# Expert layers of a two-block transformer on one core: the last rows gathered in PSUM, squares by halves, stores by quarters, and TensorE's overflow branch ahead of the last down products with a prefetch hint

## The chip, the cores and the metric

The kernel runs on one NeuronCore of a Trainium2 chip. The metric is the device time of one execution in microseconds (us). The engines are TensorE (PE; its weight loads are PEld), VectorE (DVE), ScalarE (ACT), GpSimd (POOL) and SyncE (SP), which issues most DMAs.

## What is computed

256 tokens of width 1024 go through a first block (gated delta rule beside dilated attention, then a gated feed-forward net) and a second block of two layers. Each layer of the second block is modulated by a conditioning vector:

```python
for i in range(DEPTH_2):                       # two layers
    mod = silu_c @ ada_w[i] + ada_b[i]
    sh1, sc1, g1, sh2, sc2, g2 = [m[:, None, :] for m in jnp.split(mod, 6, axis=-1)]
    h = rms_norm(x, norm_mix_g[i]) * (1.0 + sc1) + sh1
    y = diff_attention(h, ...) if i % N_MIXERS == 0 else chunked_attention(h, ...)
    x = x + g1 * y
    h = rms_norm(x, norm_ffn_g[i]) * (1.0 + sc2) + sh2
    x = x + g2 * grouped_moe(h, ...)           # 16 experts of width 512, top 2 per token
```

In `grouped_moe` every token has two experts, and `out = sum over e of gates[:, e] * ((silu(t @ w_gate[e]) * (t @ w_up[e])) @ w_down[e])`. Everything is float32.

## The kernel before

**Rows and precision.** The residual `x` stays in SBUF as two blocks of 128 tokens (t = 0, 1), each 1024 columns wide; a half is 512 columns. Large products are made of three faster ones from split operands: ACT writes the high part (`split_hi`, L656, `whi`; `shift_hi`, L882, `a_hi`), DVE subtracts it from the raw value for the low part (`split_lo`, L660, `wlo`; L896, `a_lo`), and TensorE multiplies (L670).

**Experts.** A layer takes its 16 experts as 8 pairs, 64 token slots for each expert. The weights of a pair arrive as 12 loads of 1 MB in a ring of 17 places plus two that are used once: loads 0 to 3 gate, 4 to 7 up (`pair_up`, L1268), 8 to 11 down (`pair_down`, L1278). SP issues each load when the count of used loads (`e_used`) has passed the one that held its place. In `pair_pe`, TensorE does the gate and up products into banks 0 and 1, DVE multiplies (L1517), TensorE transposes (L1341), DVE copies (L1520), TensorE scatters the previous pair's rows back to their tokens (`scatter_pe`, L670: the 0/1 matrix `sel_t` times `o_hi` and `o_lo`, four pieces n = 2 t + half), and DVE adds each piece to `x` (`scatter_dve`, L1502). For an even pair the four pieces share banks 0 and 1, so pieces 2 and 3 wait for the adds of 0 and 1. Then `sel_t` of this pair is transposed (L1312) and the down products fill banks 4 and 5.

**The end of a layer.** The last pair has its own code. `last_down_pe` makes half 0 and then half 1. For each half DVE scales the rows by the gates (`out_rows`, L1466, into `o_f`), ACT rounds them (`out_hi`, L1406), DVE makes the low part (L1471), TensorE scatters both tokens' pieces (`last_scatter_pe`, L670), and DVE adds the four pieces in the order (0, 2, 1, 3) (`last_scatter_dve`, L1502). The semaphore `x_done` counts these adds.

**The overflow branch.** If an expert has more than 64 tokens, further rounds follow. Every engine loads a flag (`value_load`, L2314 on TensorE, L2574 on ACT, L3084 on DVE) and jumps over the code of these rounds when it is zero, as it is with these inputs (the branch itself is L2315, L2575, L3085). On all engines this stands after the layer's last work.

**Layer 1's start.** ACT splits the first two weight units, then squares `x` by rows of 1024 with the sum in `sm` (`norm_sums`, L777), takes the root (L746), and splits two more units. DVE has split the same two units and inverts the roots (L795); it scales two identity matrices by them (`norm_apply`, L803); TensorE transposes and scales `x` with these in one product (`turn_pe`, L841, four banks, 16 products that show as 32 records). `shift_dve` adds the modulation bank by bank (L891), ACT and DVE split (L882, L896), and TensorE starts the q, k, v products (L670) once the first `a_lo` and `wlo` are there.

**The output.** SP waits for `x_done` and stores block 0 once three of the last four adds are done and block 1 after the fourth (L1812, 512 KB each), then waits for both.

**Order.** Nothing is scheduled automatically: each engine runs its block as written, in program order, and semaphores are the only ties.

## Time and profile before

| quantity | value |
| --- | --- |
| runs | 1143.25, 1143.96, 1144.32 us, median 1143.96 |
| profiled execution, own time | 1146.16 us |
| its span | 1144.3 us |
| TensorE clock granted, mean | 0.996 |
| busy PE / PEld / DVE / ACT / POOL | 96% / 65% / 53% / 37% / 9% |
| share of the chain that ended last | PE 82%, DVE 8%, DMA 5%, ACT 3% |
| end of layer 0's experts | 774 us (last down product), layer 1's first q, k, v product 788 us |
| layer 1's experts | 925 to 1139 us, then the stores to 1144 us |

The profile is of one execution. Busy PE is no measure of use, since its records overlap. A row that ends in `<-` and a name gives the idle time ahead of the instruction and what ended it. PEldq, ACTq, DVEq and SPq rows are instructions of an engine's sequencer. Times inside the profile count from the span's start.

### The profile page before, as it was taken

Reading aid. Unit: us, or ns where it says so; the run is one execution under the profiler, and the core shown is the slowest. Engines: PE = TensorE matmul, PEld = TensorE weight load, DVE = VectorE, ACT = ScalarE, POOL = GpSimd, SP = SyncE. Lnnn points to the kernel's source line nnn. Section 1 sums busy time; section 2 is a strip of 40 time slices with the busy share of each in tenths; the row PEclk is TensorE's granted clock in tenths of the full one; section 3 lists DMA queues with packets and bytes.
Section 4 is the critical chain, followed back from the end, with each engine's and each line's share of the span. In section 5 each row is a group of like instructions: output and inputs, shape, how many; then the busy total and the mean of one; then the engine's idle time right before and its main releaser. Section 6 shows DMA issues by size and latency. Waiting matters only on the chain.

```text
span 1144.3 us, 17406 instructions
## 1 busy us (share of the span) xinstructions
...
## 2 busy tenths in 40 slices
...
GB/s 292 300 250 273 217 314 148 258 345 213 323 329 318 241 259 320 184 266 140 402 384 409 409 409 409 409 405 225 175 294 225 246 363 410 409 409 409 409 409 239
DMA packets 165262, 356.14 MB, mean 311 GB/s; under 512 B 10936, under 2 KB 79800, under 8 KB 165056
## 3 DMA queue, kind: packets, MB, share of 16 engines
...
q14 instruction: 28, 0.23, 0.1%
...
## 4 chain that ended last, share of the span: by engine, by line
PE 82%; DVE 8%; DMA 5%; ACT 3%; issue 1%; POOL 0%; SPq 0%; POOLq 0%; DVEq 0%; ACTq 0%
PE bank L670 40%; PE bank L1268 17%; PE bank L1278 10%; DMA row<-in_moe_w_up 3%; PE bank L1237 3%; PE bank L595 2%; DMA ering<-in_ada_w 1%; PE bank L841 1%; PE bank L975 1%; DVE wlo L660 1%; PE bank L2071 1%; PE bank L1341 1%; PE bank L1006 1%; ACT whi L656 1%; DVE a_lo L872 1%
## 5 line engine op out<-in xcount | busy, mean ns | idle before, releaser
L660 DVE TENSOR_TENSOR wlo<-wraw,whi 128x1024 fp32r<-128x1024 f32 x150 | 179.2, 1222 | 58.6 <-ACT whi L656 57.9
L656 ACT ACTIVATE whi<-wraw 128x1024 fp32r<-128x1024 f32 x150 | 153.8, 1053 | 56.7 <-PE bank L670 47.8
L670 PE MATMUL bank<-a_hi,whi 128*128 128x256 f32 x512 | 146.3, 286 | 0.4 <-DVE a_lo L872 0.2
L670 PE MATMUL bank<-a_lo,whi 128*128 128x256 f32 x512 | 144.8, 283 | 0.0
L670 PE MATMUL bank<-a_hi,wlo 128*128 128x256 f32 x512 | 144.8, 283 | 0.0
L1268 PE MATMUL bank<-ering,work 128*64 128x512 f32 x544 | 121.5, 594 | 2.8 <-DMA ering<-in_moe_w_up 2.3
L1517 DVE TENSOR_TENSOR work<-work,bank 128x512 f32<-128x512 f32 x16 | 11.0, 688 | 189.3 <-PE bank L1268 189.3
L1406 ACT ACTIVATE o_hi<-work 128x512 fp32r<-128x512 f32 x32 | 20.2, 630 | 228.8 <-DVE work L1466 228.4
L670 PE MATMUL bank<-whi,a_hi 128*128 128x512 f32 x256 | 104.1, 407 | 0.8 <-DVE wlo L660 0.8
L670 PEld LDWEIGHTS bank<-a_hi,whi 128*128 128x128 f32 x512 | 98.0, 191 | 9.4 <-issue 7.4
L670 PE MATMUL bank<-whi,a_lo 128*128 128x512 f32 x256 | 99.9, 390 | 0.0
L670 PE MATMUL bank<-wlo,a_hi 128*128 128x512 f32 x256 | 99.9, 390 | 0.0
L670 PEld LDWEIGHTS bank<-a_lo,whi 128*128 128x128 f32 x512 | 98.1, 192 | 0.7
L670 PEld LDWEIGHTS bank<-a_hi,wlo 128*128 128x128 f32 x512 | 98.1, 192 | 0.0
L1268 PEld LDWEIGHTS bank<-ering,work 128*64 128x64 f32 x544 | 38.4, 137 | 79.2 <-issue 74.1
L1466 DVE SCALAR_TENSOR_TENSOR work<-bank,sm,mrow 128x512 f32<-128x512 f32 x32 | 22.7, 748 | 87.4 <-PE bank L1278 87.4
L670 PEld LDWEIGHTS bank<-whi,a_hi 128*128 128x128 f32 x256 | 48.1, 188 | 16.4 <-issue 6.5
L1394 ACT ACTIVATE work<-bank,mcol 128x256 f32<-128x256 f32 x64 | 31.8, 561 | 70.5 <-PE bank L1237 70.5
L670 PEld LDWEIGHTS bank<-whi,a_lo 128*128 128x128 f32 x256 | 48.1, 188 | 10.3
L670 PEld LDWEIGHTS bank<-wlo,a_hi 128*128 128x128 f32 x256 | 48.2, 188 | 8.8 <-issue 0.2
L1278 PE MATMUL bank<-ering,work 128*64 128x512 f32 x224 | 50.1, 595 | 0.0
L1502 DVE TENSOR_TENSOR x_res<-x_res,bank 128x512 f32<-128x512 f32 x64 | 40.3, 682 | 8.9 <-PE bank L670 8.9
...
## 6 DMA issues: line engine op xcount, KB each, us to landing
...
```

What stands on the lines that cost most here:

```text
L595: mm = nc.tensor.matmul(psum[ADA_BANK[g]][32 * q:32 * q + 32, :], silc[:, k, :], ada_part(n, q // 2)[:, (q % 2) * HALF:(q % 2 + 1) * HALF] ...
L656: nc.scalar.activation(w_hi(c), wraw[:, c % RING, :], ACT.Copy).then_inc(w_hi_done, 1)
L660: nc.vector.tensor_tensor(w_lo(u[0]), wraw[:, u[0] % RING, :], w_hi(u[0]).bitcast(F32), ALU.subtract).then_inc(w_lo_done, 1)
L670: mm = nc.tensor.matmul(out_ap, l, r, start=first and n == 0, stop=last and n == len(terms) - 1)
L841: tr = nc.tensor.matmul(dst, v, hn[:, t, 0:P], start=True, stop=True)
L1237: mm = nc.tensor.matmul(bank[:, kk * S:kk * S + cols], part[:, t, pair_cols(2 * b + kk)], sel[:, t, 0:cols // PAIR_SLOTS, :], start=n == 1 ...
L1268: mm = nc.tensor.matmul(bank[rows, :], x_e[:, k, rows], quarter(r, e, kk), start=first and kk == 0, stop=last and kk == 1)
L1278: mm = nc.tensor.matmul(psum[4 + half][rows, :], hid_t[:, m % 4, rows], quarter(r, e, half), start=first, stop=last)
L1394: ins = nc.scalar.activation(xe[:, :, k, :], gather_bank(g, b)[:, kk * S:(kk + 1) * S].rearrange("p (a c) -> p a c", a=2), ACT.Identity, b ...
L1406: nc.scalar.activation(o_hi[:, cols], o_f[:, cols], ACT.Copy).then_inc(e_o_hi, 1)
L1466: return nc.vector.scalar_tensor_tensor(out=o_f[:, cols], in0=psum[4 + half][:, :], scalar=sm[:, M_GS:M_GS + 1], in1=mrow[:, 1, cols], op0 ...
L1502: return nc.vector.tensor_tensor(xs, xs, scatter_bank(p, n)[:, :], ALU.add)
```

## The change

**Banks hold the rows.** For the second half of the columns, TensorE copies `x` into banks 6 and 7 by an identity product (`rows_into_banks`, after the second up load of the last pair). The scatters of pairs 6 and 7 for that half then accumulate onto it, so DVE adds only half 0 of both. The last pair's half 1 skips the rounding: one float32 product of `sel_t` and `o_f` for each token block instead of two split ones. DVE copies banks 6 and 7 into `x`.

**Squares by halves.** ACT squares half 0 from `x`, folds its mean and epsilon into a bias, squares half 1 straight from the banks, and takes two roots with that bias (`norm_sums_of_halves`). In layer 0, DVE's copies to `x` wait for ACT's squares of the same bank. ACT splits one unit instead of two ahead of the squares and three behind; DVE splits none ahead, and units 0 to 3 between the steps of `shift_dve`.

**Branches.** On TensorE the overflow branch moves ahead of `last_down_pe`, with a prefetch hint for it behind the second gate load of the last pair; ACT and DVE branch ahead of their last steps. The code that is jumped over changes (for TensorE one loop instead of three, and a first part that does pair 7's own work).

**Stores by quarters.** Four stores of 256 KB, two by SP (block 0) and two by ACT (block 1), each as soon as its quarter of `x` is done.

**Beside.** Ten filler products (`BUSY_NEXT`) stand ahead of layer 1's turn. One conditioning bundle (42) is loaded at the start of the feed-forward net into another place, and POOL waits for `mod_rows` there.

```diff
+LAST_TWO = (PAIRS - 2, PAIRS - 1)
+BUSY_NEXT = 10
-ADA_TAIL = [0, 1, 2, 0, 1, 2, 11, 12, 14, 15, 13, 16, 2, 13, 16, 2]
+ADA_TAIL = [0, 1, 2, 0, 1, 2, 11, 12, 14, 15, 17, 16, 2, 13, 16, 2]
+ADA_EARLY = 42
...
+        def store_quarter(eng, n):
+            rows_, cols = slice(n % T * P, (n % T + 1) * P), slice(n // T * HALF, (n // T + 1) * HALF)
+            eng.wait_ge(x_done, X_AT["moe", 1] - X_W + n + 1)
+            eng.dma_start(out[0, rows_, cols], x[:, n % T, cols]).then_inc(x_rows, 16)
...
+        def norm_sums_of_halves(act):
+            for t in range(T):
+                act.wait_ge(x_done, X_AT["moe", 0] - X_W + t + 1)
+                nc.scalar.activation(hn[:, t, 0:HALF], x[:, t, 0:HALF], ACT.Square,
+                                     accum_out=sm[:, M_MS + t:M_MS + t + 1]).then_inc(nrm_sq, 1)
+            act.wait_ge(nrm_sq, 2 * 5 + 2)
+            nc.scalar.activation(sm[:, M_MS:M_MS + T], sm[:, M_MS:M_MS + T], ACT.Identity, bias=sm[:, M_EPS:M_EPS + 1],
+                                 scale=1.0 / D).then_inc(nrm_sq, 1)
+            for t in range(T):
+                act.wait_ge(e_sct, 4 * PAIRS - T + t + 1)
+                nc.scalar.activation(hn[:, t, HALF:D], psum[6 + t][:, :], ACT.Square,
+                                     accum_out=sm[:, M_SS + t:M_SS + t + 1]).then_inc(nrm_sq, 1)
+            act.wait_ge(nrm_sq, 2 * 5 + 5)
+            for t in range(T):
+                ins = nc.scalar.activation(sm[:, M_RS + t:M_RS + t + 1], sm[:, M_SS + t:M_SS + t + 1], ACT.Sqrt,
+                                           bias=sm[:, M_MS + t:M_MS + t + 1], scale=1.0 / D)
+            ins.then_inc(nrm_rs, 1)
...
+            on_rows = p in LAST_TWO and half == 1
             return products(scatter_bank(p, n)[:, :], [(sel_t[:, t, :], part[:, half * HALF:(half + 1) * HALF])
-                                                       for part in (o_hi, o_lo)], True, True)
+                                                       for part in (o_hi, o_lo)], not on_rows, not on_rows)
+        def rows_into_banks():
+            for t in range(T):
+                mm = nc.tensor.matmul(psum[6 + t][:, :], ident, x[:, t, HALF:D], start=True, stop=False)
+            return mm
...
+                    if p == PAIRS - 1 and kind == 0 and j == 1:
+                        branch_ahead.append(pe.mark_branch_hint_location())
+                    if p == PAIRS - 1 and kind == 1 and j == 1:
+                        pe.wait_ge(x_done, X_AT["wo", l] + X_W * (PAIRS - 2))
+                        rows_into_banks()
...
-            for half in range(2):
-                pe.wait_ge(e_o_lo, 2 * q + half + 1)
-                for t in range(T):
-                    scatter_mm(PAIRS - 1, 2 * t + half).then_inc(e_sct, 1)
+            pe.wait_ge(x_done, X_AT["moe", l] - X_W)
+            pe.wait_ge(e_o_lo, split_rows(l, PAIRS - 1, 0))
+            for t in range(T):
+                scatter_mm(PAIRS - 1, 2 * t).then_inc(e_sct, 1)
+            pe.wait_ge(e_o, 2 * (q + 1))
+            for t in range(T):
+                nc.tensor.matmul(psum[6 + t][:, :], sel_t[:, t, :].bitcast(F32), o_f[:, HALF:D], start=False,
+                                 stop=True).then_inc(e_sct, 1)
...
-            for t in range(T):
-                sp.wait_ge(x_done, X_AT["moe", 1] - (T - 1 - t))
-                sp.dma_start(out[0, t * P:(t + 1) * P, :], x[:, t, :]).then_inc(x_rows, 16)
-            sp.wait_ge(x_rows, 16 * (T + 1))
+            for n in range(0, 2 * T, 2):
+                store_quarter(sp, n)
+            sp.wait_ge(x_rows, 16 * (2 * T + 1))
...
+                if l == 1:
+                    busy(psum[2], BUSY_NEXT)
                 pe.wait_ge(x_done, X_AT["ffn"] if l == 0 else X_AT["moe", 0])
...
+                over = pe.value_load(ints[0:1, 0:1], min_val=0, max_val=1)
+                pe.br_cond(over > 0, f"over{l}", f"over{l}_end").branch_hint(branch_ahead[l])
+                with nc.body(f"over{l}", valid_engines=[pe.engine]):
+                    over_begin_pe(pe, l)
...
+                nc.switch_bb(f"over{l}_end")
+                last_down_pe(pe, l)
                 last_scatter_pe(pe, l)
-                over = pe.value_load(ints[0:1, 0:1], min_val=0, max_val=1)
-                with pe.If(over > 0):
...
+            for n in range(1, 2 * T, 2):
+                store_quarter(act, n)
...
-                shift_dve(dve, 3 + 3 * l, mcol[:, l, 0:8], mcol[:, l, 8:16])
+                shift_dve(dve, 3 + 3 * l, mcol[:, l, 0:8], mcol[:, l, 8:16],
+                          lambda b: splits(U_QKV[1] + b + 1) if l == 1 and b < 4 else None)
...
-                last_out_dve(dve, l)
-                last_scatter_dve(dve, l)
...
+                last_out_dve(dve, l)
+                last_scatter_dve(dve, l)
```

TensorE in layer 0's last pair before, from the second pieces of pair 6's scatter (L670) over the transposes of `sel_t` (L1312) to the first down products (L1278):

```order
L670 MATMUL bank0<-o_hi_82,sel_t_80 128x512 [waits x_done]
L670 MATMUL bank0<-o_lo_81,sel_t_80 128x512
L670 MATMUL bank1<-o_hi_82,sel_t_80 128x512 [waits x_done]
L670 MATMUL bank1<-o_lo_81,sel_t_80 128x512
L1312 MATMUL bank3<-con_68,work_76 128x128 [waits e_sel_t,e_sel_g]
L1312 MATMUL bank3<-con_68,work_76 128x128
L1278 MATMUL bank4<-last_place_77,work_76 64x512 [waits e_in5,e_o,e_hid_t]
L1278 MATMUL bank4<-grow0_74,work_76 64x512
```

TensorE in the same stretch now, with the flag's load and the branch behind the transposes; L1620 is the first row of the code that is jumped over:

```order
L681 MATMUL bank1<-o_hi_82,sel_t_80 128x512
L681 MATMUL bank1<-o_lo_81,sel_t_80 128x512
L681 MATMUL bank7<-o_hi_82,sel_t_80 128x512
L681 MATMUL bank7<-o_lo_81,sel_t_80 128x512
L1355 MATMUL bank3<-con_68,work_76 128x128 [waits e_sel_t,e_sel_g]
L1355 MATMUL bank3<-con_68,work_76 128x128
L2421 TENSOR_LOAD ints_61 [waits e_o,e_hid_t]
L2421 ISA x2
L2422 COMPARE_AND_BRANCH
L1620 MATMUL bank6<-x_res_66,con_68 64x512 x2
L1620 MATMUL bank7<-x_res_66,con_68 64x512 x2
```

The two waits for `x_done` are gone, the pieces of half 1 go to banks 6 and 7, and the flag's load and the branch stand where the down products followed at once.

TensorE at the end of layer 0 before, from the last scatter to the branch:

```order
L670 MATMUL bank0<-o_hi_82,sel_t_80 128x512 [waits e_o_lo,e_sel_t]
L670 MATMUL bank0<-o_lo_81,sel_t_80 128x512
L670 MATMUL bank6<-o_hi_82,sel_t_80 128x512
L670 MATMUL bank6<-o_lo_81,sel_t_80 128x512
L670 MATMUL bank1<-o_hi_82,sel_t_80 128x512 [waits e_o_lo]
L670 MATMUL bank1<-o_lo_81,sel_t_80 128x512
L670 MATMUL bank7<-o_hi_82,sel_t_80 128x512
L670 MATMUL bank7<-o_lo_81,sel_t_80 128x512
L2314 TENSOR_LOAD ints_61
L2314 ISA x2
L2315 COMPARE_AND_BRANCH
```

TensorE there now, from the last scatter over the fillers (L1275) to the first product of layer 1's turn (L870):

```order
L681 MATMUL bank0<-o_hi_82,sel_t_80 128x512 [waits e_o_lo,x_done,e_sel_t]
L681 MATMUL bank0<-o_lo_81,sel_t_80 128x512
L681 MATMUL bank1<-o_hi_82,sel_t_80 128x512
L681 MATMUL bank1<-o_lo_81,sel_t_80 128x512
L1437 MATMUL bank6<-work_76,sel_t_80 128x512 [waits e_o]
L1437 MATMUL bank7<-work_76,sel_t_80 128x512
L1275 MATMUL bank2<-con_68 128x128 x10
L870 MATMUL bank4<-hn_67,x_res_66 128x128 [waits hn_done,x_done]
```

Half 1 waits for `e_o`, DVE's scaled rows, where it waited for `e_o_lo`; it is one product for each bank; ten fillers stand ahead of the turn, and the branch is gone from here.

DVE before, from the scaling of the last pair's half 1 to the branch:

```order
L1466 SCALAR_TENSOR_TENSOR work<-bank,sm,mrow 128x512 [waits e_used]
L1471 TENSOR_TENSOR o_lo<-work,o_hi 128x512 [waits e_o_hi]
L1502 TENSOR_TENSOR x_res<-x_res,bank 128x512 [waits e_sct] x4
L3084 TENSOR_LOAD ints [waits table_done]
L3084 ISA x2
```

DVE before, behind the branch, from the splits of two weight units (L660) to the modulation of the second bank (L891):

```order
L660 TENSOR_TENSOR wlo<-wraw,whi 128x1024 [waits w_hi_done] x2
L795 RECIPROCAL sm<-sm 128x2 [waits nrm_rs]
L803 TENSOR_SCALAR hn<-con,sm 128x128 [waits nrm_inv]
L803 TENSOR_SCALAR hn<-con,sm 128x128
L891 TENSOR_SCALAR work<-bank,mcol 128x256 [waits tr_done]
L891 TENSOR_SCALAR work<-bank,mcol 128x256
L891 TENSOR_SCALAR work<-bank,mcol 128x256 [waits tr_done]
L891 TENSOR_SCALAR work<-bank,mcol 128x256
```

DVE now, from the scaling of half 1 (L1519) to the splits (L671):

```order
L1519 SCALAR_TENSOR_TENSOR work<-bank,sm,mrow 128x512 [waits e_used]
L1556 TENSOR_TENSOR x_res<-x_res,bank 128x512 [waits e_sct] x2
L1565 COPY x_res<-bank 128x512 [waits nrm_sq] x2
L824 RECIPROCAL sm<-sm 128x2 [waits nrm_rs]
L832 TENSOR_SCALAR hn<-con,sm 128x128 [waits nrm_inv]
L832 TENSOR_SCALAR hn<-con,sm 128x128
L920 TENSOR_SCALAR work<-bank,mcol 128x256 [waits tr_done]
L920 TENSOR_SCALAR work<-bank,mcol 128x256
L920 TENSOR_SCALAR work<-bank,mcol 128x256 [waits tr_done]
L920 TENSOR_SCALAR work<-bank,mcol 128x256
L925 TENSOR_TENSOR a_lo<-work,a_hi 128x512 [waits a_hi_done]
L671 TENSOR_TENSOR wlo<-wraw,whi 128x1024 [waits w_hi_done] x2
```

The low part of the rounding, two of the four adds and the branch are gone, two copies from the banks wait for ACT's squares (`nrm_sq`), and the splits moved from ahead of the reciprocal to behind the first `a_lo`; the third and fourth split follow the second and third `a_lo`.

## Rows read from the trace of the kernel before

**Rows 1.** View of the chain that ended last, layer 0's end; start us, us, what

```profile
774.27 0.76 DVE work L1466
...
777.50 1.89 ACT whi L656 x2
779.39 2.09 ACT hn L777 x4
...
781.51 0.31 ACT sm L746
...
782.04 0.49 DVE hn L803 x2
...
782.67 5.59 PE bank L841 x32
788.25 11.77 PE bank L670 x51
```

**Rows 2.** Timeline of DVE; start us, us, what, [idle before <-releaser]

```profile
789.47 1.00 DVE L891 TENSOR_SCALAR work<-bank,mcol 128x256 f32<-128x256 f32 x2
...
1137.11 2.47 DVE L1502 TENSOR_TENSOR x_res<-x_res,bank 128x512 f32<-128x512 f32 x4
```

**Rows 3.** Timeline of PE and SP, layer 1's last pair and stores

```profile
1118.96 1.94 PE L1268 MATMUL bank<-he_raw,work 128*64 128x512 f32 x8 [0.62 <-DMA he_raw<-in_moe_w_up]
1121.53 0.64 PE L1268 MATMUL bank<-con,work 128*64 128x512 f32 x1 [0.63 <-DMA row<-in_moe_w_up]
...
1126.89 0.19 PEld L670 LDWEIGHTS bank<-o_hi,sel_t 128*128 128x128 f32 x1 [0.30 <-DVE x_res L1502]
...
1127.77 0.64 PE L1278 MATMUL bank<-last_place,work 128*64 128x512 f32 x1
...
1130.49 0.20 PEld L1278 LDWEIGHTS bank<-work 128*64 128x64 f32 x4 [0.81 <-DMA work<-in_moe_w_down]
...
1131.40 0.59 PE L1278 MATMUL bank<-last_place,work 128*64 128x512 f32 x1
...
1134.94 0.50 PE L670 MATMUL bank<-o_hi,sel_t 128*128 128x512 f32 x1
...
1139.02 1.83 SPq L1812 DMA_DIRECT2D out_x<-x_res  x2
```

**Rows 4.** The sequencers' branches and flag load; min/median/max ns, starts

```profile
L2315 PEldq COMPARE_BRANCH  x2: 3557/3628/3700, 777.3 to 1137.9; - x2
...
L2193 PEldq COMPARE_BRANCH  x9: 76/208/239, 254.9 to 390.9; - x9
...
L2314 PEldq TENSOR_LOAD <-ints x2: 315/398/482, 776.5 to 1137.3; - x2
```

**Rows 5.** Timeline, layer 0's start (the same turn there)

```profile
419.21 3.84 PE L841 MATMUL bank<-hn,x_res 128*128 128x128 f32 x32
...
422.23 0.68 DVE L896 TENSOR_TENSOR a_lo<-work,a_hi 128x512 fp32r<-128x512 f32 x1
```

**Rows 6.** Stretches; us, PE, PEld, DVE, ACT, POOL busy, clock, DMA share, GB/s

```profile
778.00:780.00 2.00, 0.00 (x0) 0.00 (x0) 1.66 (x3) 2.00 (x3) 0.00 (x0) 0.89 0.08 25
780.00:782.00 2.00, 0.00 (x0) 0.00 (x0) 1.66 (x3) 1.97 (x6) 0.00 (x0) 0.50 0.10 9
...
786.00:788.00 2.00, 2.00 (x18) 2.00 (x17) 1.54 (x4) 0.98 (x2) 2.00 (x5) 0.90 0.78 184
...
1060.00:1100.00 40.00, 39.21 (x202) 17.88 (x200) 10.66 (x19) 6.42 (x12) 0.00 (x0) 1.00 1.03 409
```

**Rows 7.** Durations of one operation, ns min/median/max

```profile
L660 DVE TENSOR_TENSOR wlo<-wraw,whi x150: 1190/1221/1228, 10.2 to 843.5; 128x1024 fp32r<-128x1024 f32 x150
...
L1406 ACT ACTIVATE o_hi<-work x32: 629/630/636, 591.4 to 1135.8; 128x512 fp32r<-128x512 f32 x32
```

**Rows 8.** Landing of the output's stores and of 128 KB loads

```profile
DMA to landing us min/median/max: 3.4/3.8/4.3
...
work<-rel_rows SPq DMA_DIRECT2D x16, 128.0 KB, 3.5
```

149 lines of the change are left out of this document (102 added, 47 removed).

## The prediction, made before the changed kernel had run

> **What bounds the kernel now.** I read the chain that ended last first: it is TensorE for 82% of the span, so time can only be won where TensorE waits for something else on it. The change touches two such places. At layer 0's end [rows 1], between the last down product and layer 1's first q, k, v product at 788.25, the chain runs through DVE's scaling (774.27), ACT's splits and squares (777.50 to 781.5), the roots, DVE's identities and TensorE's turn. The reader is to see that TensorE idles there, and that the turn itself, at 5.59, is longer than the same turn at layer 0's start, 3.84 [rows 5]: the granted clock was 0.50 of full speed in 780 to 782 and 0.90 in 786 to 788 [rows 6], so it began at 1.2 GHz and ended at 2.4. At the end of the program, DVE's four adds take 2.47 [rows 2], and the stores follow. Between these places layer 1 is TensorE's: whatever comes earlier at 788 comes earlier at 925. Layer 1's expert loads are saturated (409 GB/s, DMA share 1.03 in 1060 to 1100 [rows 6]), but each is released by TensorE's count of used loads, so the whole stream shifts with TensorE.
>
> **Part 1, the last pair up to the down products.** TensorE gains two identity products of 512 columns in float32. They show as four records; a 512-column float32 record takes 0.44 (eight steps from 1131.40 to 1134.94 [rows 3]), so 1.8. They stand between up loads 5 and 6. A load needs TensorE for four steps, 1.76, and loads come every 2.57 (1118.96 to 1121.53 [rows 3]); so 0.8 is free ahead of load 6 and 0.8 ahead of load 7, and about 0.2 is late at the end. The scatter of pair 6 loses its two waits for DVE, one of which is the 0.30 at 1126.89 [rows 3]; I put the gain at 0.8 to 1.0, so the down products could start near 1127.0 instead of 1127.77. That gives nothing by itself: the weight load at 1130.49 waited 0.81 for the last down load, and half 0 can't end before 1130.49 + 0.88 = 1131.4, which is where it ends now (half 1 starts at 1131.40). What it gives is room: eight steps (3.5) ahead of 1131.4 allow a start at 1127.9, so **0.9 is free** for what the change puts there, the flag's load and the branch. DVE drops two adds per layer there and gains its own branch; both lie beside the down products.
>
> **Part 2, the branch.** The sequencer's load of the flag takes 0.32 to 0.48, and TensorE's branch over the overflow code took 3.56 and 3.70; the loop's backward branch took 0.08 to 0.24, nine times [rows 4]. Both long ones are hidden now: in layer 0 the turn waits for DVE until 782.67, and in layer 1 nothing follows. The change puts them on the path. With a hint that works I take the price of the short ones: 0.4 for the flag, some 0.2 for the comparison (an estimate) and 0.2 for the branch, all in the 0.9 that is free, hence 0. The bounds are 0 and, unhinted, 3.7 less what is free; that end is a rival below. The Trainium skill (Runtime: NRT & Kernel Launch, Instruction fetch mechanics) says that a taken branch whose target isn't in the engine's window of two pages must fetch the target first; by that rule the trace agrees with the long and the short rows, and an unhinted branch costs here what the rival says.
>
> **Part 3, layer 0's end to layer 1's first product**, in before's times. DVE scales half 1 until 775.03 [rows 1]. TensorE needs no rounding and runs its two float32 products in 4 x 0.44: banks 6 and 7 are done at about 776.2 and 777.1. DVE adds half 0 at 0.62 each (2.47 / 4 [rows 2]), until 775.7 and 776.4. ACT splits one unit (0.95 [rows 1]) at 774.3, then squares. A square of 1024 columns is 1.04 (2.09 for two [rows 1]); half of it costs between 0.52 (in proportion) and 0.81 (a 512-column pass of ACT, 0.63 [rows 7], plus a read of the sum that I put at 0.18 at most); I take 0.65, nearer the pass. So 775.8, 776.4, 777.1, the bias to 777.4, the bank squares to 778.7, the roots to 779.1 (0.31 [rows 1] and a second, overlapped). DVE's second copy, 0.7, starts at 778.7 and holds the reciprocal until 779.4. From the root's end to the turn it is 0.85 now (781.82 to 782.67 [rows 1]); with the copy in the way the turn starts at **780.2 instead of 782.67**, and at 780.8 with the dear squares. The fillers, 20 records, keep TensorE busy from 777.1 to about 779.4, so the idle time ahead of the turn is near 1 us, where it now is 5; I take the full clock, and the turn's 3.84 [rows 5].
> The first q, k, v product then waits for DVE: the first `a_lo` is there 3.7 after the turn's start (419.21 to 422.91 [rows 5]), and now a split of 1.19 to 1.22 [rows 7] follows, 4.9 in all: 785.1 against 788.25, a gain of 3.1. Behind that DVE needs 1.0 to modulate a bank [rows 2], 0.7 for `a_lo` and 1.2 for a split, 2.9 per unit, where TensorE needs 12 x 0.23 (11.77 for 51 [rows 1]) = 2.8. It loses 0.1 to 0.2 in each of two units, 0.25. That is 2.85, or 2.2 with the dear squares; **I take 2.6**. Low end: dear squares and a turn that again takes 5.6, with the split behind it: 780.8 + 5.6 + 1.2 = 787.6 and 0.25, a gain of 0.4. High end 3.1.
>
> **Part 4, the output.** Layer 1's scaled half 1 is ready 360.8 later, 1135.8. The products end at 1136.95 and 1137.8, DVE adds until 1137.1 and copies until 1137.8 and 1138.45. The last store is issued at 1138.5; now it is at 1139.6, when the fourth add ends (1137.11 + 2.47 [rows 2]): 1.1 earlier. Then the bytes: the two stores of 512 KB land in 3.4 and 4.3, the second behind the first, and loads of 128 KB took 3.5 [rows 8]. The last quarter has 256 KB ahead of it that was issued 0.65 earlier, which at 409 GB/s is just gone. Alone it is 3.4 less 0.64 for half the bytes, 2.8; as dear as the small loads it is 3.5. I take 3.1, a gain of 1.2 on 4.3. Together **2.3**, between 0.9 (landing still 4.3, DVE 0.2 late) and 3.0. The Trainium skill (DMA: Bandwidth & Descriptors, Anatomy of one DMA) puts a transfer at 2.0 and bytes / 436 GB/s, estimated 2.6 for a quarter; the 3.4 for 512 KB is above its 3.2, and the gain would be 2.8.
>
> **Part 5, beside.** Bundle 42 goes out ahead of the feed-forward net instead of behind it, POOL waits for `mod_rows` there with the copies of the bias rows queued behind, which wait for the net's steps anyway, and the last expert place waits for the bundle, long used by then. At layer 0's start TensorE runs bundles and fillers in unchanged order up to 419.21 [rows 5]; a MB less in flight there could bring it 0.2, a MB more ahead of the net could cost as much; I take 0.
>
> **Sum.** 2.6 + 2.3 = 4.9. The profiled execution took 1146.16 (span 1144.3), which would be 1141.3; it lies 2.2 above the median of the runs, 1143.96, from which the forecast is **1139.1**. The bounds of the parts, 1.3 to 6.1, make 1137.9 to 1142.7.
>
> **Rivals.**
> (a) The hint doesn't cover the branch, in either layer. Its place is TensorE's queue ahead of `last_down_pe`; the sequencer runs ahead of the array, so I put the branch's start at 1126.5, half a microsecond before TensorE runs dry; it ends 3.63 later at 1130.1, 2.2 past the free 1127.9. TensorE has then idled for 3 us, and with no work in 778 to 782 the clock was at 0.50 by 780 and back at 1.00 only in 786 to 788, some 3.6 us after the turn's start [rows 1, 6]; the down products lose half of that, 1.8. So 4.0 per layer, 8.0 - 4.9 = 3.1 slower: 1147.1. For it: both long rows; the fetch would also run against a saturated DMA stream. Against it: the mark stands six up and gate loads, 15 us, ahead of the branch. It decides against the change once the branch costs over 2.5 past its room in both layers.
> (b) It fails in one layer only, since the jumped-over code and its distance from the mark are not at the same place of memory in both: 4.9 - 4.0 gives 1143.1.
> (c) Layer 0's gain is smaller: the clock falls in spite of the fillers, or DVE becomes the bound with its splits. With 0.4 to 1.0 for part 3 it is 1141.0. The half-speed rows speak for it, the filled gap against it.
> (d) The quarters land no sooner, as smaller pieces on two queues: 0.9 for part 4, 1140.5. For it are the 128 KB loads at 3.5 [rows 8]. The Trainium skill (DMA: Bandwidth & Descriptors, Bandwidth) advises batches of 1 MiB or more; by that rule the halves of before move their bytes better than the quarters.
> (e) What layer 0 gains is lost in layer 1's saturated loads: only part 4 is left, 1141.7. Against it is that SP waits for TensorE's counts there.
>
> **How the numbers follow.** Forecast 0.62, (a) 0.10, (b) 0.10, (c) and (d) together 0.12, (e) 0.06. A measurement of this kernel can tell about 0.2% from no change, 2.3 us, so faster means below 1141.7. The forecast, (c), (d) and half of (e) are faster, 0.77; (b) and the other half of (e) are within, 0.13; (a) is slower, 0.10. The range leaves out (a) and a little at each end, and takes in (b): 1137.7 to 1143.4.
>
> **What the profile of the changed kernel would show.** TensorE's two COMPARE_BRANCH rows below 0.3 (or at 3.6, rival (a)); the last down products of layer 1 ending within 0.2 of the landing of the last load, and no gap ahead of them; 32 turn records in 3.8 with a granted clock of 1.00, starting about 6 us after DVE's scaling of half 1, not 8.4; the first q, k, v product about 10.8 after it, not 14.0; the same distance from there to layer 1's last scaling as now (347); the last store issued 3.4 after its scaling and the span ending 3.5 after that. I am wrong if the fetch isn't hidden, if ACT's bank squares cost over 0.9 each, or if a quarter takes 4 us to land.

## The result, and the profile after

The changed kernel took 1138.03 us, the median of six runs (1136.80 to 1139.83); before, in six runs of the same comparison, 1144.3 (1143.25 to 1146.46). The ratio is 0.9937, 95% interval 0.9926 to 0.9948. On the 1143.96 from which the forecast was made that is 1136.8: faster, as forecast, but 2.3 below the forecast of 1139.1 and 0.9 below the range's low end, 1137.7 (the 1138.03 itself, beside a before of 1144.3, lies just inside). Something gained more than I gave it.

The profiled execution of after had a span of 1138.0 (own time 1139.83), that of before 1144.3 (1146.16): 6.3 between them. The chain that ended last, at layer 0's end, which answers to [rows 1]:

```profile
775.20 0.75 DVE work L1519
...
776.58 1.34 ACT hn L795 x4
...
777.95 0.30 ACT sm L798
778.25 0.58 ACT hn L802 x2
...
778.86 1.29 DVE x_res L1565 x2
780.14 0.08 DVE sm L824
...
780.25 0.49 DVE hn L832 x2
...
780.88 1.14 PE bank L870 x8
...
782.05 1.90 DVE work L920 x4
783.95 0.60 DVE a_lo L925
784.55 1.15 DVE wlo L671
```

Where before's chain shows ACT's two splits (1.89) and two squares of whole rows (2.09), this one has four short squares (a square and the read-out of its sum count as two: L795 x4 and L802), and the turn starts 5.68 behind the scaling instead of 8.40. The timelines of PE and DVE (start us, us, what, [idle before <-releaser]) and the same stretch's row of the windows (columns as in [rows 6]) show the turn and what TensorE waits for behind it:

```profile
780.88 3.81 PE L870 MATMUL bank<-hn,x_res 128*128 128x128 f32 x32 [0.64 <-DVE hn L832]
785.74 0.50 PE L681 MATMUL bank<-whi,a_hi 128*128 128x512 f32 x1 [1.05 <-DVE wlo L671]
```
```profile
782.05 1.90 DVE L920 TENSOR_SCALAR work<-bank,mcol 128x256 f32<-128x256 f32 x4 [1.31 <-PE bank L870]
```
```profile
780.00:784.00 4.00, 3.36 (x31) 3.20 (x30) 2.65 (x9) 3.40 (x5) 3.49 (x7) 1.00 0.40 85
```

The turn takes 3.81 at a granted clock of 1.00, as at layer 0's start [rows 5], instead of 5.59. TensorE then waits 1.05 for DVE's split, while DVE had idled 1.31 ahead of the turn's first bank. The branch (min/median/max ns, starts; [rows 4]) and TensorE's weight loads behind it (timeline of PEld, [rows 3]):

```profile
L2422 PEldq COMPARE_BRANCH  x2: 352/364/377, 767.0 to 1123.7; - x2
```
```profile
767.43 0.13 PEld L1308 LDWEIGHTS bank<-last_place,work 128*64 128x64 f32 x1 [0.19 <-issue]
...
769.28 0.20 PEld L1308 LDWEIGHTS bank<-work 128*64 128x64 f32 x4 [0.79 <-DMA work<-in_moe_w_down]
770.64 0.20 PEld L1308 LDWEIGHTS bank<-work 128*64 128x64 f32 x4 [1.16 <-DMA work<-in_moe_w_down]
```

The branch is down from 3.6 to 0.36, and the last down products still wait 0.79 and 1.16 for their loads: it costs nothing. Last, the stores (rows of the tile `out_x`; [rows 8]) and DVE's timeline ahead of the last:

```profile
L631 SPq DMA_DIRECT2D out_x<-x_res x2: 356/358/360, 1133.4 to 1134.7; - x2
L631 ACTq DMA_DIRECT2D out_x<-x_res x2: 338/370/402, 1134.0 to 1135.6; - x2
...
DMA to landing us min/median/max: 2.1/2.1/2.1
```
```profile
1132.02 0.75 DVE L1519 SCALAR_TENSOR_TENSOR work<-bank,sm,mrow 128x512 f32<-128x512 f32 x1 [1.22 <-PE bank L1308]
...
1134.85 0.69 DVE L1565 COPY x_res<-bank 128x512 f32<-128x512 f32 x1 [0.17 <-PE bank L1437]
```

The last store lands in 2.1, not in the forecast 3.1 and not in before's 4.3.

I cut every profiled execution at the same four events: DVE's last scaling of layer 0, TensorE's first product of layer 1, DVE's last scaling of layer 1, the span's end. This table serves all experiments; the last column is the median of all runs, us. Before stands there with the runs shared with after; in the later comparisons its median was 1144.8 to 1145.3, and each ratio below is to the runs of before of its own comparison. Where a median is set against after's 1138.03, that wander of 1 stands between them, so I give the ratio too where it matters.

| kernel | last scaling, layer 0 | to the turn | turn | to the first product | from there to the last scaling, layer 1 | to the span's end | median |
|---|---|---|---|---|---|---|---|
| before | 774.27 | 8.40 | 5.59 | 13.93 | 346.86 | 9.24 | 1144.3 |
| after | 775.20 | 5.68 | 3.81 | 10.54 | 346.28 | 5.98 | 1138.03 |
| e1, no hint | 779.44 | 5.67 | 3.81 | 10.53 | 353.87 | 5.96 | 1151.31 |
| e5, no fillers | 775.00 | 5.68 | 5.30 | 12.02 | 346.35 | 6.03 | 1139.35 |
| e6, splits ahead | 771.83 | 8.46 | 3.81 | 12.28 | 346.42 | 5.97 | 1141.22 |
| e7, whole squares | 774.26 | 6.78 | 3.81 | 11.65 | 347.33 | 6.06 | 1139.63 |
| e9, first split early | 774.35 | 5.68 | 3.81 | 9.49 | 346.22 | 6.04 | 1136.63 |
| e10, bundle 42 late | 774.10 | 5.68 | 3.81 | 10.54 | 346.58 | 5.98 | 1138.86 |
| e2, two stores | 774.62 | 5.67 | 3.81 | 10.52 | 346.59 | 7.07 | 1138.30 |
| e3, quarters by SP | 774.20 | 5.68 | 3.81 | 10.53 | 346.37 | 6.00 | 1138.37 |
| e18, e9 and last quarter cut | 771.63 | 5.67 | 3.81 | 9.49 | 346.44 | 6.64 | 1137.05 |
| e13, DVE's branch late | 772.89 | 5.68 | 3.81 | 10.54 | 346.47 | 6.40 | 1138.62 |
| e14, ACT's branch late | 772.70 | 5.68 | 3.81 | 10.54 | 346.40 | 5.96 | 1137.49 |
| e16, TensorE's branch late | 774.04 | 5.68 | 3.81 | 10.53 | 346.59 | 7.44 | 1139.58 |
| e17, all three late | 771.29 | 5.67 | 3.81 | 10.53 | 346.31 | 7.47 | 1138.41 |
| e4, before, quarters | 773.67 | 8.39 | 6.57 | 14.71 | 346.44 | 9.18 | 1145.56 |
| e11, before, hint | 772.77 | 8.39 | 5.96 | 14.11 | 346.44 | 9.18 | 1145.69 |
| e12, before, both | 775.01 | 8.39 | 5.75 | 13.92 | 346.54 | 8.93 | 1146.00 |
| e20, before, no branches | 773.25 | 8.40 | 5.36 | 13.75 | 346.82 | 8.28 | 1143.98 |
| e21, e20 with quarters | 772.27 | 8.40 | 5.81 | 13.96 | 346.45 | 7.32 | 1142.18 |

The first column wanders by 2 and more between kernels whose code ahead of it is the same, which is why medians of a few runs can't part effects of 1. Most stretches behind it repeat within 0.1 (346 within 0.4), so the verdicts below are read from them. The exception is a turn at a fallen clock: in the six kernels with before's end of layer 0 it took 5.36 to 6.57, and the first product came at 13.75 to 14.71. One row is one execution, and whether the clock falls can differ between executions of one kernel (e5 and e6 below). After against before is +0.93, -3.39, -0.58 and -3.26, together -6.3; of these only -3.39 and -3.26 are beyond what unchanged stretches do by themselves.

### The profile page after: what moved, and what is told of

Its sections match the earlier page's. It is cut to its first block, busy times and chain, and to the rows that moved or that the text cites. A ratio compares the mean times of both kernels' runs of the same rounds, so it can differ in the third digit from the quotient of the medians.

```text
span 1138.0 us, 17466 instructions
## 1 busy us (share of the span) xinstructions
PE 1104.3 (97%) x6898; PEld 748.4 (66%) x6898; DVE 600.1 (53%) x1158; ACT 423.7 (37%) x735; POOL 101.4 (9%) x193
## 4 chain that ended last, share of the span: by engine, by line
PE 82%; DVE 7%; DMA 5%; ACT 3%; issue 1%; POOL 0%; POOLq 0%; SPq 0%; DVEq 0%; ACTq 0%
PE bank L681 40%; PE bank L1298 18%; PE bank L1308 9%; DMA work<-in_moe_w_down 3%; PE bank L1267 3%; PE bank L600 2%; DMA ering<-in_ada_w 1%; PE bank L1005 1%; DVE wlo L671 1%; PE bank L2177 1%; PE bank L870 1%; PE bank L1036 1%; PE bank L1391 1%; PE bank L2228 1%; DVE a_lo L901 1%
## 5 line engine op out<-in xcount | busy, mean ns | idle before, releaser
L671 DVE TENSOR_TENSOR wlo<-wraw,whi 128x1024 fp32r<-128x1024 f32 x150 | 179.3, 1222 | 58.1 <-ACT whi L667 57.8
L1519 DVE SCALAR_TENSOR_TENSOR work<-bank,sm,mrow 128x512 f32<-128x512 f32 x32 | 22.7, 748 | 89.5 <-PE bank L1308 89.5
L1298 PE MATMUL bank<-work 128*64 128x512 f32 x188 | 43.2, 592 | 0.0
```

Source lines behind the costliest of these rows:

```text
L671: nc.vector.tensor_tensor(w_lo(u[0]), wraw[:, u[0] % RING, :], w_hi(u[0]).bitcast(F32), ALU.subtract).then_inc(w_lo_done, 1)
L1298: mm = nc.tensor.matmul(bank[rows, :], x_e[:, k, rows], quarter(r, e, kk), start=first and kk == 0, stop=last and kk == 1)
L1519: return nc.vector.scalar_tensor_tensor(out=o_f[:, cols], in0=psum[4 + half][:, :], scalar=sm[:, M_GS:M_GS + 1], in1=mrow[:, 1, cols], op0 ...
```

## Experiments on TensorE's branch

**e1, the hint taken out.**

```diff
-                    if p == PAIRS - 1 and kind == 0 and j == 1:
-                        branch_ahead.append(pe.mark_branch_hint_location())
-                pe.br_cond(over > 0, f"over{l}", f"over{l}_end").branch_hint(branch_ahead[l])
+                pe.br_cond(over > 0, f"over{l}", f"over{l}_end")
```

> The changed kernel without the branch hint; everything else the same. Theory (the hint alone makes the branch cheap, and the price of the whole design hangs on it): both COMPARE_BRANCH rows of TensorE go from 0.35-0.38 back to 3.5-3.7, the last down products of each layer start about 3.2 later than the changed kernel's, of which about 1.9 is hidden behind the last load (their half 1 waits for it until 770.6 now), so 1.4 to 2.0 late per layer, and if the granted clock falls in the gap up to 4.0: 3 to 8 in all, 1140 to 1145. Rival 1: the sequencer runs so far ahead of the array that the fetch is over before TensorE runs dry; then nothing changes, although the rows show 3.6. Rival 2: the fetch runs against the saturated stream of expert loads and takes over 5.

1151.31 (ratio to before 1.0053, 1.0038 to 1.0069): 13 slower than after, slower than before, and beyond the 1145 that I had put as the worst. The sequencer's row, the chain, and two windows (columns as in [rows 6]):

```profile
L2420 PEldq COMPARE_BRANCH  x2: 5532/5918/6303, 764.0 to 1128.3; - x2
```
```profile
764.14 0.22 PE bank L1355 x2
764.36 5.96 issue
770.33 9.09 PE bank L1308 x32
```
```profile
764.00:768.00 4.00, 0.36 (x3) 0.12 (x1) 1.15 (x3) 0.00 (x0) 0.00 (x0) 0.94 1.05 390
768.00:772.00 4.00, 1.68 (x4) 0.53 (x6) 0.00 (x0) 0.00 (x0) 0.00 (x0) 0.50 1.04 381
```

The branch took 5.5 and 6.3, not 3.6, as in rival 2 of its expectation. It now runs beside loads at 390 GB/s (DMA share 1.05), where before's ran beside little (25 GB/s in 778 to 780, [rows 6]); that the loads are what made it longer is the likeliest reading, but nothing was varied to show it. TensorE stood for 5.96, its granted clock fell to 0.50, and the down products took 9.09, and 9.89 in layer 1. From the end of the pair's transposes (L1355 starts at 764.0, at 767.1 in after) to the last scaling it is 15.5 instead of 8.1 in layer 0. So rival (a) had the mechanism right and the price wrong: 4.0 per layer forecast, 7.4 measured in layer 0 and 7.6 in the stretch with layer 1.

**e11, the hint put into the kernel before, the branch left behind the last scatter** (the mark and `.branch_hint` from above added, with the branch written out as in the changed kernel).

> The kernel before with the branch hint alone: TensorE's branch stays where it was, behind the last scatter, and the two 512 KB stores stay. In before that branch runs its 3.70 from 1137.9 to 1141.6, across the stores' issue; the second store's issue took 1.23 there, and 0.36 where no long branch is beside it (changed kernel, and the changed kernel with two stores). Theory (the branch's code fetch delays the last store, and moving the branch ahead with a hint is what cleared the end): branch rows 0.4, both issues 0.36, the last landing 3.1 instead of 4.3, layer 1's last scaling to the span's end 8.1 instead of 9.24, about 1.1 less in the whole: 1142.9 against 1144. Rival (the size of the stores or the place of the adds is the cause): 9.2 again and no change.

The branch fell to 0.36, but 1145.69 against 1145.12 (1.0013, 1.0001 to 1.0024) and an end of 9.18: nothing gained, as its rival had it. The second store's issue still took 1.18 and its landing 4.3. My theory, that the fetch of the branch itself held the store up, fell in this form.

## Experiments on layer 0's end

**e5, the fillers ahead of the turn left out.**

```diff
-BUSY_NEXT = 10
+BUSY_NEXT = 0
```

> The changed kernel without its 10 filler products (20 records, 2.39) ahead of layer 1's turn. TensorE then idles from 778.0 to 780.9, 2.9 instead of 0.64. Theory (the fillers hold the granted clock at 1.00): the clock falls as in before, where TensorE idled 4.6 ahead of the turn; the turn takes 5.0 to 5.6 instead of 3.81, and the first product comes 1.2 to 1.8 later, 1139.4 in the whole. Rival (2.9 idle is too short for the clock to fall): turn 3.81, clock 1.00, no change.

Timeline of PE, and a window in the turn:

```profile
780.68 5.30 PE L870 MATMUL bank<-hn,x_res 128*128 128x128 f32 x32 [2.88 <-DVE hn L832]
```
```profile
780.00:782.00 2.00, 1.32 (x6) 1.35 (x7) 0.50 (x3) 2.00 (x3) 1.69 (x4) 0.60 0.15 33
```

After 2.88 of idleness the turn takes 5.30; the granted clock is 0.60 in this stretch (1.00 at its start and 0.50 at its end, its two levels, 2.4 and 1.2 GHz), the first product is 1.48 later, and the median 1.3 higher (ratio 0.9944, 0.9927 to 0.9960, against after's 0.9937). The profiled execution was the slowest of four. The fastest, 1137.96, had a mean granted clock of 1.000, the others 0.998 or 0.999 (after's six had 0.999 or 1.000), so the gap most likely doesn't let the clock fall in every execution. Ten products that compute nothing are worth 1.48 where it falls.

**e6, the splits where before had them.**

```diff
 last_scatter_dve(dve, l)
+                if l == 0:
+                    splits(U_QKV[1] + 2)
...
-                    splits(U_QKV[1] + 1)
+                    splits(U_QKV[1] + 2)
```

> The changed kernel with before's order of the splits: ScalarE rounds two weight units ahead of the squares instead of one, and VectorE splits both low halves ahead of the norm instead of behind the first a_lo. Theory (the moved splits are what opened the path at layer 0's end): the squares start at 777.2 after a second rounding of 0.95 instead of 776.58, 0.6 late, and VectorE's two splits of 1.15 stand behind its copies and ahead of the reciprocal; the turn starts 2.3 to 2.9 later, the first product no longer waits 1.05 for a split: first product 11.8 to 12.4 behind the last scaling instead of 10.54, 1139.3 to 1139.9. Rival (VectorE's splits fall into its 1.7 idle): under 11.2.

In the profiled execution the first product comes at 12.28, 1.74 late, as expected; the turn starts 2.78 later. The chain shows DVE's two splits between its copies and the reciprocal; below it, the turn in the timeline of PE:

```profile
776.00 1.29 DVE x_res L1565 x2
777.28 2.27 DVE wlo L671 x2
779.55 0.09 DVE sm L824
```
```profile
780.29 3.81 PE L870 MATMUL bank<-hn,x_res 128*128 128x128 f32 x32 [3.42 <-DVE hn L832]
```

But that execution was the fastest of six, 1138.40, and the only one with a mean granted clock of 1.000. The other five, 1140.74 to 1143.18, had 0.997 to 0.999, four of them below the lowest of after's six. The median is 1141.22, and the ratio to before 0.9970 (0.9957 to 0.9982), clear of after's 0.9926 to 0.9948. So the old order of the splits costs over 3, not 1.74. The likeliest reason is that TensorE's gap grows from 0.64 to 3.42 with it and the clock mostly falls in it, as in e5; no trace of one of the five slower executions shows it. That it did not fall in these 3.42, and did fall in e5's 2.88, also says that the length of the gap alone doesn't decide.

The splits have a partner that no experiment varied. In before, ACT's branch and its load of the table for the root stood ahead of its splits, and DVE's branch ahead of its own. The first three rows are before's, from the timelines of ACT and DVE, the last is after's:

```profile
776.00 1.28 ACT L762 ACT_TABLE_LOAD   x1 [0.32 <-issue]
779.14 2.36 DVE L660 TENSOR_TENSOR wlo<-wraw,whi 128x1024 fp32r<-128x1024 f32 x2 [0.34 <-issue]
781.84 0.17 DVE L795 RECIPROCAL sm<-sm 128x2 f32<-128x2 f32 x1 [0.34 <-ACT sm L746]
754.96 1.28 ACT L773 ACT_TABLE_LOAD   x1 [0.36 <-issue]
```

The changed kernel branches and loads the table 20 us ahead of the last scaling, where before did both behind it, so ACT is free for its split when the scaling starts. Alone this could have brought no more than the 0.34 by which DVE waited for the root, as DVE's splits held the reciprocal until 781.50 anyway; with the splits out of the way it is part of what lets the squares start early.

**e7, squares of whole rows, behind the copies.**

```diff
-                    norm_sums_of_halves(act)
+                    for t in range(T):
+                        act.wait_ge(x_done, X_AT["moe", 0] - (T - 1 - t))
+                        nc.scalar.activation(hn[:, t, :], x[:, t, :], ACT.Square, accum_out=sm[:, M_SS + t:M_SS + t + 1])
...
-                if l == 0:
-                    dve.wait_ge(nrm_sq, 2 * 5 + 4 + t)
-                else:
-                    dve.wait_ge(e_sct, 4 * turn_of(l, PAIRS - 1) + T + t + 1)
+                dve.wait_ge(e_sct, 4 * turn_of(l, PAIRS - 1) + T + t + 1)
```

> The changed kernel with ScalarE's squares of whole rows from the residual, as before the change, once DVE has copied each row block's second half out of PSUM (three small operations on ScalarE stand in for the missing signals). DVE's copies then wait for TensorE alone. Theory (the squares by halves on the rows in PSUM are the core of what layer 0's end gained): the squares start at 778.0 and 778.7 and end at 780.7 instead of 779.2, the turn starts 1.3 to 1.8 later than 5.68 behind the last scaling, 7.0 to 7.5, and the first product 11.9 to 12.3 behind it instead of 10.54; 1139.4 to 1139.8. Rival (the reads from PSUM with their two read-outs cost what they save): within 0.5 of 10.54.

11.65 instead of 10.54, 1.11 late, just under the 11.9 to 12.3 expected; the median is 1.6 higher (ratio 0.9947, 0.9930 to 0.9963). The next stretch is longer too, 347.33: TensorE waits 1.2 in it for loads of `in_moe_w_up`, where it waits 0.4 in after. But the three stand-ins were on its path with 0.70 (0.21 and 0.02 each), where after has one operation of 0.30 in their place; without them about 0.7 would be left. The squares by halves are thus the smaller piece of layer 0's gain: the splits moved behind the norm (1.74 at full clock, over 3 by the median) and the fillers (1.48 where the clock falls) are each worth more. These prices overlap and don't add up to the 3.39.

A version in which DVE copies a bank while ACT squares it wasn't run.

**e9, DVE's first split in its idle 1.31.**

```diff
         def shift_dve(dve, turn, gain, shift, behind):
 
+            behind(0)
             for b in range(5):
```

> The changed kernel with DVE's first low split of layer 1 put ahead of its wait for the turn, in the 1.31 it idles there (780.73 to 782.05), instead of behind the first a_lo. Theory (TensorE's first q, k, v product waits 1.05 for that split, since the turn ends at 784.69 and the split at 785.7): the first product starts 1.0 to 1.2 earlier, 9.4 instead of 10.54 after the last scaling, and all that follows with it: 1137.0 against 1138.0. Rival (DVE's later splits are then the bound, so TensorE waits within the first units instead): first product earlier by 1.0, but the distance from it to layer 1's last scaling grows by as much, 347.3 instead of 346.3, and the time stays.

The chain, which now goes from the turn straight to the products:

```profile
780.03 3.81 PE bank L870 x32
...
783.84 16.38 PE bank L681 x71
```

9.49 instead of 10.54: 1.05 gained, and nothing given back (346.22). The median is 1136.63, ratio to before 0.9927 (0.9914 to 0.9941), the lowest of all kernels run, though its interval overlaps that of after.

**e10, bundle 42 loaded behind the net again.**

```diff
-ADA_TAIL = [0, 1, 2, 0, 1, 2, 11, 12, 14, 15, 17, 16, 2, 13, 16, 2]
+ADA_TAIL = [0, 1, 2, 0, 1, 2, 11, 12, 14, 15, 13, 16, 2, 13, 16, 2]
```

> The changed kernel with bundle 42 loaded where before had it, behind the feed-forward net. Theory (the early bundle is neutral in time): layer 0's first down product and last scaling at the same place within 0.5 of the changed kernel's runs, 1138.0 +- 1. Rival 1 (the early MB held the first block up, where the changed kernel's profile ran 1.7 late at 424): about 1.5 less, 1136.5. Rival 2 (it gained there): 0.5 to 1.5 more.

1138.86, every stretch as in after. Part 5 is worth nothing either way that can be told here.

## Experiments on the output

**e2, two stores of 512 KB in the changed kernel.**

```diff
-            for n in range(0, 2 * T, 2):
-                store_quarter(sp, n)
+            for t in range(T):
+                sp.wait_ge(x_done, X_AT["moe", 1] - (T - 1 - t))
+                sp.dma_start(out[0, t * P:(t + 1) * P, :], x[:, t, :]).then_inc(x_rows, 16)
```

> The changed kernel with before's two stores of 512 KB on SP's queue, each when both halves of its row block are written; the work of TensorE and DVE ahead of them is the changed one. It parts the end's 3.26 into what the copies from PSUM brought and what the smaller stores brought. Theory (the landing of a 256 KB quarter, 2.1, is what was mis-sized): the stores are issued at the same times as the quarters of half 1, 2.0 and 2.9 after the last scaling, but the last lands in 3.4 to 4.3 instead of 2.1, so layer 1's last scaling to the span's end is 7.3 to 8.2 instead of 5.98, 1138.3 to 1139.2 in all. Rival (the end gained by the earlier issue alone, the size does not matter): it stays within 0.3 of 5.98.

End 7.07, so smaller stores bring 1.09 here, less than the 1.3 expected at least. But the two landed in 2.6 and 3.1, each issued in 0.36, where in before the same stores took 3.4 and 4.3, the second with an issue of 1.23. The size leaves 1.2 unexplained.

**e4, quarters in the kernel before** (the changed kernel's `store_quarter`, called by SP and ACT as there).

> The kernel before with nothing but the four quarter stores of the changed kernel (halves 0 by the order of the adds, SP and ACT one row block each). The four adds of 0.62 stay. Theory: last store issued at the end of the fourth add as before, but its landing 2.1 instead of 4.3; layer 1's last scaling to the span's end 9.24 before, here 7.0 to 7.5; 1141.8 to 1142.3 if 1144.0 is before. Rival (a quarter lands sooner only because the copies leave the queue empty ahead of it): 8.5 to 9.2, no measurable change.

**e12, the same with the branch hint.**

> The kernel before with the branch hint and the four quarter stores. Quarters alone left the end at 9.18 (9.24 before), with issues of 0.79 and 1.31 on ScalarE's queue and landings up to 4.3 while TensorE's branch took 3.92 beside them. Theory (quarters only pay when no code fetch runs beside them): branch 0.4, the four issues 0.34 to 0.40, the last landing 2.1, the end 7.1 to 7.4, 1142.0 against 1144. Rival (quarters gain nothing, only the hint does): the end is that of the kernel before with the hint alone, 8.1.

Ratios 1.0001 (0.9991 to 1.0010) and 1.0005 (0.9995 to 1.0014); ends 9.18 and 8.93. Alone, the quarters bring 0.06, and with the hint 0.3: both theories failed, and neither kernel gains anything that can be measured in the whole. ACT's issues took 0.79 and 1.31 in e4, 0.34 and 0.77 in e12, and landings went up to 4.3 and 3.9. What before and its variants share with each other, and not with after, shows in the DMA queues around the stores (queue: packets, MB, share of 16 engines). First before, then after:

```profile
q1 hardware_dynamic: 288, 1.05, 42.8%
q8 instruction: 2, 0.03, 2.4%
q14 instruction: 1, 0.01, 0.3%
```
```profile
q1 hardware_dynamic: 288, 0.52, 23.8%
q10 hardware_dynamic: 288, 0.52, 23.4%
```

Code packets (kind "instruction") move among before's stores from 1138.0 on, and none among after's from 1132.0 on. All engines jump over layer 1's overflow code; before they did so at 1136.4 (ACT), 1137.9 (TensorE) and 1139.1 (DVE), after at 1111.8, 1123.7 and 1125.0. Three kernels put these branches back, one by one and together, in layer 1 only. Their overflow rounds would come too late for the last scatter, so they serve inputs without overflow, as this one is.

**e13, DVE's branch late; e14, ACT's; e16, TensorE's (with its hint); e17, all three.** For TensorE:

```diff
+                def over_rounds_pe():
                     over = pe.value_load(ints[0:1, 0:1], min_val=0, max_val=1)
...
+                if l == 0:
+                    over_rounds_pe()
                 last_down_pe(pe, l)
                 last_scatter_pe(pe, l)
+                if l == 1:
+                    over_rounds_pe()
```

> The changed kernel with VectorE's branch over layer 1's overflow code put back behind its last copy, where before had it (its overflow rounds would then be too late for the last scatter; this input takes none). Wanted: why the last store of before took 4.3 and its issue 1.23, when the same 512 KB store landed in 3.1 with an issue of 0.36 in the changed kernel with two stores; the branch hint in before left it at 4.3 and 1.18, so TensorE's fetch is not it. In before a code packet (queue q14) moves at 1141.0, beside the second store; in the changed kernel none does. Theory D (VectorE's jump at the end fetches code beside the stores): a q14 packet shows again among the stores, one of the last issues takes 0.8 to 1.3, and layer 1's last scaling to the span's end is 6.7 to 7.2 instead of 5.98. Rival (the fetch is another engine's, or has no part in it): issues 0.34 to 0.40, landings 2.1, 5.98.

> The changed kernel with ScalarE's branch over layer 1's overflow code put back behind its rounding of the last half 0, near where before had it (again of use only without overflow, as here). Theory A (ScalarE's jump near the end fetches code, the q14 packet of 1137.0 in before, and holds what follows on its queue, here the two quarters it stores): the code packet shows about 1 after the branch, ScalarE's first issue takes 0.8 instead of 0.34, the end is 6.3 to 7.2 instead of 5.98. Rival: the branch is over by 1131, three before the first store, and the end stays at 5.98.

> The changed kernel with TensorE's hinted branch over layer 1's overflow code put behind the last scatter, where before had it (of use only without overflow, as here). 
> The changed kernel with the branches of TensorE, ScalarE and VectorE over layer 1's overflow code all put back behind their last work of that layer. VectorE's alone put a q14 packet (0.3) among the stores and the last quarter landed in 2.4, the end at 6.40. Theory (the place of the branches is what before and its variants share): issues of 0.8 to 1.3 and landings of 3 to 4 as in before with quarters (2.6 to 4.3), the end at 7.2 to 8.0. Rival (the branches' place has only the 0.4 of VectorE's and the cause is elsewhere, such as the four adds ahead of the stores): 6.4 to 6.6.

The ends are 6.40, 5.96, 7.44 and 7.47 instead of 5.98 (the theories of e13 and e14 had wanted at least 6.7 and 6.3, with a long issue: neither came, and no issue was long). For e16 the branch, the landings, and the queues among the stores:

```profile
L2423 PEldq COMPARE_BRANCH  x2: 381/414/447, 765.8 to 1132.6; - x2
```
```profile
DMA to landing us min/median/max: 2.5/2.7/3.5
```
```profile
q8 instruction: 1, 0.02, 0.8%
```

One packet of 16 KB (the whole run of after moved 50 of them, 0.82 MB) took 0.8% of 16 engines' 7.6 us (1131 to 1138.6), which is 1.0 of one engine. A branch of 0.45, hinted, behind all of TensorE's work, is followed by a quarter that lands in 3.5 instead of 2.1, 1.46 at the end. The end of e13 moved by 0.42, with one q14 packet and a landing of 2.4; ACT's branch moves nothing, three us ahead of the first store. The Trainium skill (Runtime: NRT & Kernel Launch, Instruction fetch mechanics) says that a taken branch outside the two loaded pages of 16 KiB forces a DMA fetch of its target; the 0.02 MB of a q8 packet agree. That such packets hold data transfers up is read from the rows here: 1.46 with a q8 packet among the stores (e16), 0.42 with a q14 packet (e13), nothing with none (e14).

e17 fits my theory by its 7.47, inside the 7.2 to 8.0, but none of its issues was long (0.34 to 0.40), and it is no worse than e16 with TensorE's branch alone. So this was only one direction. The other:

**e20, the kernel before without the three branches and their overflow code in layer 1** (overflow rounds of layer 1 are left out), **and e21, the same with quarters.**

```diff
-                over = pe.value_load(ints[0:1, 0:1], min_val=0, max_val=1)
-                with pe.If(over > 0):
+                if l == 0:
+                    over = pe.value_load(ints[0:1, 0:1], min_val=0, max_val=1)
+                    with pe.If(over > 0):
```

> The kernel before without TensorE's, ScalarE's and VectorE's branch and overflow code of layer 1 (it leaves out the overflow rounds of layer 1, which this input doesn't take); stores and adds as in before. Theory (code packets behind those branches share the DMA engines with the stores): no q8 or q14 packet among the stores; they land in 2.6 and 3.1 as in the changed kernel with two stores, and the last is issued 4.5 behind layer 1's last scaling as in before: the end at 7.6 to 7.8 instead of 9.24, some 1.5 less in the whole. Rival (the four adds ahead of the stores, or the issue of 1.23, have another cause): the landing stays at 4.0 or more and the end at 8.6 to 9.2.

> The same kernel with the quarter stores. In before they brought 0.06. Theory: in an end free of code packets they land in 2.1 as in the changed kernel, and the end is 4.5 and 2.1, 6.6 to 6.8, a whole 1.0 below the same kernel with two stores. Rival (quarters only pay behind the copies out of PSUM): within 0.3 of that kernel.

Ends 8.28 and 7.32 instead of 9.24 and 9.18. The stores of e20:

```profile
L1812 SPq DMA_DIRECT2D out_x<-x_res x2: 357/358/359, 1137.8 to 1138.4; - x2
...
DMA to landing us min/median/max: 2.7/3.0/3.4
```

No code packet moves among them, the long issue is gone, and the landing is 3.4 instead of 4.3. I had expected 3.1 and an end of 7.6 to 7.8: the stores follow each other by 0.6 here and by 0.9 in e2, and the second stands behind the first's bytes. With the branches gone the quarters are worth 0.96, where they were worth 0.06; e21 as a whole is 0.9975 of before (0.9965 to 0.9984), e20 0.9994 (0.9983 to 1.0005). Its 6.6 to 6.8 was missed too: landings went up to 2.3, and issue and landing don't add up to the end, since some 0.4 to 0.5 follows the last landing, in after 1135.5 + 2.1 against 1138.0.

**e3, all quarters by SP** (its loop runs over all four, ACT's is dropped), **and e18, e9's kernel with the last quarter in two pieces of 64 rows, one by SP and one by ACT.**

> The changed kernel with all four quarters issued by SP. Theory (the second queue is of no use, since issues take 0.36 and stand 0.6 to 0.9 apart): landings 2.1 and the end at 5.98 within 0.1. Rival (two queues let two stores be worked on at once): the last lands 0.3 to 0.5 later, the end at 6.3 to 6.5.

> The kernel with VectorE's first split ahead of the shift, and besides the last quarter stored as two pieces of 64 rows, 128 KB each, by SP and by ScalarE at once. Theory (a landing is a fixed part and bytes over 400 GB/s; both pieces share that rate): the last lands in 2.0 to 2.1 and the end stays at 5.9 to 6.0; the whole as with the first split ahead, 1136.6. Rival 1 (each piece is worked on by itself, half the bytes): landing 1.8, the end at 5.7. Rival 2 (more pieces cost more, as the small loads of 128 KB at 3.5 in before): the end at 6.3 or later.

6.00: the second queue has no part in it. 6.64: the cut made the end 0.60 worse than e9's 6.04; the two issues took 0.56 and 0.58 instead of 0.36 and 0.40, and the last landing 2.7. The median is 1137.05, no better than 1136.63.

## Why the prediction was right in direction and short in size

- **Part 1 and part 2 were right.** The last down products wait for their loads in both layers, and the hinted branch is hidden. The comparison took 0.36, not below 0.3. Rival (a) didn't happen; e1 shows what it would have cost, 13 in the two layers and not 8.0, so 1151 and not 1147.
- **Part 3, forecast 2.6, measured 3.39.** Its working held: the turn started 5.68 behind the scaling (5.93 by my steps), took 3.81 at full clock, and the first product came 4.86 behind its start (4.9). Two steps failed. "It loses 0.1 to 0.2 in each of two units" didn't happen: between 785 and 1133 TensorE waited for a split once, the 1.05 ahead of the first product; and "dear squares" pulled 2.85 down to 2.6, though the pass with its read-out cost 0.6 to 0.7, the value I had taken. Before's turn at a fallen clock took 5.36 to 6.57 in six executions of kernels with before's end of layer 0, so my 5.59 was near its cheap end. The idle time ahead of the turn, 0.64, bore out "near 1 us"; e6 shows that a full clock after a longer gap is a matter of luck.
- **Part 4, forecast 2.3, measured 3.26. This is the step that failed.** The issue moved by 1.0 (4.54 to 3.5 behind the scaling), close to the 1.1 forecast. The landing I put at 3.1 for a quarter, with 2.8 and 3.5 as its ends; it was 2.1, outside my own bounds. (The part's high end, 3.0, didn't follow from them either: 1.1 and the 1.5 of a landing in 2.8 are 2.6.) I had worked it out from the stores' 3.4 and 4.3 as if these were the price of 512 KB. They were its price at an end with three branches and their code packets. Without them the stores take 2.7 and 3.4 (e20), and my own step, 0.64 off for half the bytes, makes 2.1 of the 2.7. By the kernels with branches and stores set one at a time, the end falls from 9.24 to 8.28 by the branches' leaving, to 7.32 by quarters, and to 5.98 by the copies out of PSUM and the rest of the change: 0.96, 0.96 and 1.34. Another order gives other shares: quarters first bring 0.06 (e4), and TensorE's branch put back last costs 1.46 (e16).
- I saw that the change puts TensorE's branch on the path and asked what that may cost. I didn't ask what its leaving the end would free, since "in layer 1 nothing follows". The last stores followed. Rival (d), that quarters land no sooner, would have been right in the kernel before (e4); with the branches gone from the end it is wrong (e21).
- **Part 5** is neutral, as taken.
- **The two pages named in part 4 and rival (d).** The Trainium skill's advice (DMA: Bandwidth & Descriptors, Bandwidth) to batch transfers to 1 MiB speaks of rate; at the end of a program the last landing counts, and there halves cost 1.09 (e2). The Trainium skill's fit (the same page, Anatomy of one DMA), which it gives for DMAs issued by GpSimd, makes an estimated 2.6 for a quarter, where 2.1 was measured for stores issued by SP and ACT: the measurement decides.
- What stays open: which of the three branches made the long issues of 0.8 to 1.3. They are in all four kernels with before's branches in layer 1 and in none without, but not in e17 with the same three behind the changed kernel's copies. Nor does the delay follow the count of packets: with the hint before's end has one q8 packet instead of two, and is 9.18 instead of 9.24 (e11). And of the 7.2 that the ratio gives, 6.65 are in the two stretches; the rest is within the scatter of the part ahead of them.
